# Hybrid block kernel: recurrent gates of two channel tiles placed later on TensorE, and one tile's output matrices moved from GpSimd to VectorE

### Which function is being tuned?

```python
# gates and recurrence, in both directions, on the convolved xr (512 channels, blocks of 64)
r = sigmoid(einsum('blhi,hij->blhj', xb, w_r) + b_r)
i = sigmoid(einsum('blhi,hij->blhj', xb, w_i) + b_i)
a = exp(-LRU_C * r * softplus(-lam))
u = sqrt(-expm1(2.0 * log_a)) * (i * xc)
h = associative_scan(linear, (a, u))
o_lru = gelu(gr) * (h_f + h_b)
# state space: 32 groups of 16 channels, 64 complex states, in both directions
y = einsum('blgn,gcn->blgc', hr, c_re) - einsum('blgn,gcn->blgc', hi, c_im) + d_skip * u
# mixer
mixed = sum_k sigmoid(gate_k) * (branch_k @ w_branch_k);  x = x + mixed @ w_out
```

### What does the change do?

In `EARLY` the gates of tile 1 move behind the projection u3, the chunk turn X0 and the projection gr1, and the gates of tile 2 behind the projection gr2. The order of weight slabs follows the list, so u3 becomes slab 8 and gr1 slab 9. VectorE makes the forward half of tile 1's output matrices as well, just ahead of the lag kernels of tile 0, and GpSimd keeps tiles 2 and 3.

```diff
--- before.py
+++ after.py
@@ -102,8 +102,8 @@
 
 EARLY = [("P", ("xr", 0)), ("P", ("xr", 1)), ("P", ("xr", 2)), ("P", ("xr", 3)), ("C", 0), ("P", ("u", 0)),
          ("G", 0), ("P", ("gr", 0)), ("H", 0), ("P", ("u", 1)), ("P", ("u", 2)),
-         ("G", 1), ("P", ("gr", 1)), ("H", 1), ("P", ("u", 3)), ("X", 0), ("P", "k"), ("W", 0), ("U", 0), ("X", 1),
-         ("G", 2), ("P", ("gr", 2)), ("U", 1), ("S", 0), ("X", 2), ("H", 2), ("P", "v"), ("W", 1), ("D", 2), ("U", 2), ("X", 3),
+         ("P", ("u", 3)), ("X", 0), ("P", ("gr", 1)), ("G", 1), ("H", 1), ("P", "k"), ("W", 0), ("U", 0), ("X", 1),
+         ("P", ("gr", 2)), ("G", 2), ("U", 1), ("S", 0), ("X", 2), ("H", 2), ("P", "v"), ("W", 1), ("D", 2), ("U", 2), ("X", 3),
          ("P", ("gr", 3)), ("U", 3), ("S", 1), ("G", 3), ("P", ("q", 0)), ("V", 0), ("W", 2), ("D", 3), ("H", 3),
          ("P", ("q", 1)), ("S", 2), ("P", ("q", 2)), ("W", 3), ("P", ("q", 3)), ("S", 3), ("A", 0),
          ("P", ("g", 1, 0))]
@@ -731,10 +731,9 @@
                     pool.sem_inc(pool_pass, 1)
 
             pool.wait_ge(full["big"], BIG.index(("pv", KT - 1)) + 1)
-            for ct in range(1, CT):
+            for ct in range(2, CT):
                 b = ct % 2
-                if ct >= 2:
-                    pool.wait_ge(full["big"], BIG.index(("y1", ct - 2, 1)) + 1)
+                pool.wait_ge(full["big"], BIG.index(("y1", ct - 2, 1)) + 1)
                 tv = [t.rearrange("p (g j c) -> p g j c", g=4, j=L + 1) for t in (tmpC, tmpD)]
                 power_up, c_of = output_factors(0, ct)
                 link(nc.gpsimd.tensor_tensor(tv[0], power_up(0), c_of(0), MUL))
@@ -745,7 +744,7 @@
                 link(nc.gpsimd.tensor_tensor(tmpC, tmpC, tmpD, ADD))
                 nc.gpsimd.tensor_scalar(cp[:, b, 1].rearrange("p g m -> p (g m)"), tmpC, -1.0, None,
                                         MUL).then_inc(cp_ready, 1)
-                pool.wait_ge(cp_ready, ct)
+                pool.wait_ge(cp_ready, ct - 1)
 
             pool.wait_ge(full["tp"], TP.index(("y3", CT - 1)) + 1)
             pool.dma_start(g2b, norm2_g.partition_broadcast(P)).then_inc(late_in, 16)
@@ -1009,8 +1008,8 @@
                 branch(1, d)
             def ssm_kernels(ct):
 
-                if ct:
-                    pe.wait_ge(cp_ready, ct)
+                if ct >= 2:
+                    pe.wait_ge(cp_ready, ct - 1)
                 pe.wait_ge(cp_back, ct + 1)
                 pe.wait_ge(bbd_ready, 2 * ct + 2)
                 for name, d, off in (("kf", 0, 0), ("kb", 1, C)):
@@ -1907,6 +1906,8 @@
                         rest_of(("p", 0, d // 2))
                     for step, ct in SSM_STEPS.get((b, d), []):
                         if step == "K":
+                            if ct == 0:
+                                output_matrices_back(1, (0,))
                             lag_kernels(ct)
                             if (b, d) == (0, 2):
                                 rest_of(("g", 0, 2))
```

### What did one profiled run look like?

The page is one execution under the profiler, slowest core; times in us unless marked ns, Lnnn a source line. Parts: engine busy times, 40 slices in busy tenths (PEclk is TensorE's granted clock), DMA queues, the critical chain, the costliest instruction groups (busy, mean ns, idle before and its releaser), DMA issues.

```text
span 789.8 us, 10566 instructions
## 1 busy us (share of the span) xinstructions
PE 695.0 (88%) x3642; PEld 509.3 (64%) x3642; DVE 474.3 (60%) x800; ACT 350.6 (44%) x523; POOL 306.6 (39%) x407
## 2 busy tenths in 40 slices
PE   2999499988899999959999999999878999999940
PEld 2877367776676768747877777455675676666610
DVE  4799745784756569755642256112684777766617
ACT  5337468654665552113424431112253566655403
POOL 2495625443777778854600200000251233323100
PEclk9899799999999999979999999999897999999985
DMA  8431131202111222323243793010719999999436
GB/s 239 90 100 54 54 80 27 55 27 81 54 53 32 76 80 80 88 60 94 58 103 96 222 338 126 0 54 27 203 55 326 371 343 324 343 342 346 155 120 255
DMA packets 113682, 111.21 MB, mean 141 GB/s; under 512 B 15651, under 2 KB 101823, under 8 KB 113576
## 3 DMA queue, kind: packets, MB, share of 16 engines
q1 hardware_dynamic: 106944, 100.15, 40.3%
q0 software_dynamic: 6144, 9.95, 3.9%
q10 hardware_dynamic: 552, 0.56, 0.2%
HBM read 103.96 MB, written 12.66 MB: 148 GB/s over the span
## 4 chain that ended last, share of the span: by engine, by line
PE 48%; DVE 13%; issue 12%; POOL 10%; DMA 7%; SPq 6%; ACT 2%; POOLq 1%; DVEq 0%
PE big L847 7%; PE big L1107 7%; PE big L849 7%; PE big L848 7%; PE big L1194 4%; SPq L603 4%; POOL X L725 4%; POOL X L729 3%; PE tp L828 3%; PE big L1042 2%; SPq L607 2%; DMA r<-in_moe_w 2%; PE sc L1171 2%; PE sc L1172 2%; PE sc L1173 2%
## 5 line engine op out<-in xcount | busy, mean ns | idle before, releaser
L847 PE MATMUL big<-hnh,wh 128*128 128x512 f32 x336 | 136.3, 406 | 11.7 <-ACT r L1331 10.4
L848 PE MATMUL big<-hnl,wh 128*128 128x512 f32 x336 | 132.9, 396 | 0.0
L849 PE MATMUL big<-hnh,wl 128*128 128x512 f32 x336 | 132.9, 395 | 0.0
L492 DVE TENSOR_TENSOR wl<-wraw,wh 128x1024 fp32r<-128x1024 f32 x52 | 69.9, 1345 | 47.1 <-ACT wh L1272 45.9
L1272 ACT ACTIVATE wh<-wraw 128x1024 fp32r<-128x1024 f32 x58 | 60.6, 1052 | 58.9 <-PE big L849 28.8
L847 PEld LDWEIGHTS big<-hnh,wh 128*128 128x128 f32 x336 | 64.4, 192 | 33.5 <-issue 16.8
L849 PEld LDWEIGHTS big<-hnh,wl 128*128 128x128 f32 x336 | 64.2, 191 | 14.0
L848 PEld LDWEIGHTS big<-hnl,wh 128*128 128x128 f32 x336 | 64.4, 192 | 12.7
L1194 PE MATMUL big<-r,late 128*128 128x512 f32 x128 | 58.2, 597 | 4.2 <-DMA r<-in_moe_w 2.7
L1107 PE MATMUL big<-r,mix 128*128 128x512 f32 x128 | 57.8, 597 | 1.8 <-DVE mix L1804 1.5
L1171 PE MATMUL sc<-w13h,xgTh 128*128 128x512 f32 x128 | 53.7, 419 | 2.0 <-DVE xgTl L2084 1.9
(11 more groups left out here) (332 smaller groups left out, 1486.1 us busy)
## 6 DMA issues: line engine op xcount, KB each, us to landing
r<-in_moe_w SPq DMA_DIRECT2D x32, 1024.0 KB, 13.6
wraw<-in_w_in SPq DMA_DIRECT2D x38, 512.0 KB, 3.8
h<-in_moe_w SPq DMA_DIRECT2D x8, 1024.0 KB, 12.2
act<-in_moe_w SPq DMA_DIRECT2D x8, 1024.0 KB, 12.9
wraw<-in_w_branch SPq DMA_DIRECT2D x8, 512.0 KB, 4.2
r<-in_w_out SPq DMA_DIRECT2D x8, 512.0 KB, 7.8
r<-in_x SPq DMA_DIRECT2D x4, 512.0 KB, 6.3
wraw<-in_w_in SPq DMA_DIRECT2D x8, 256.0 KB, 3.5
```

The lines of the kernel that those rows point to most:

```text
L492: tensor_tensor(wl[:, m % 2, :], wraw[:, m % WR, :], wh[:, m % 2, :].bitcast(f32), SUB).then_inc(lo_done(m)[0], 1)
L847: mmul(bank[:, :], w[0][:, k, :], rhs[0][:, k, :], start=(k == 0), stop=False)
L848: mmul(bank[:, :], w[0][:, k, :], rhs[1][:, k, :], start=False, stop=False)
L849: ins = mmul(bank[:, :], w[1][:, k, :], rhs[0][:, k, :], start=False, stop=(k == ks - 1))
```

### What were the times without the change?

| | before |
|---|---|
| median of 3 runs | 791.02 us (788.67 to 791.97) |
| the profiled execution | 791.52 us, span 789.8 us |
| mean granted TensorE clock | 0.954 |
| TensorE matmul busy | 695.0 us, 88% |
| VectorE busy | 474.3 us, 60% |
| ScalarE busy | 350.6 us, 44% |
| GpSimd busy | 306.6 us, 39% |

### Did it help?

Change in run time: +1.0%.

The changed kernel takes 797.96 us (median of 6 runs, 796.20 to 801.17) against 790.64 us before (6 runs, 788.67 to 791.97): a ratio of 1.0101, 95% interval 1.0084 to 1.0119. That is slower by about 1%.

What follows compares the result with a forecast made beforehand. It took TensorE as nearly full to the scan's end, held at the moved gates by ScalarE's program order, and output products by the turned states; -0.3 + 5 - 2.5, about +2.2 us on 791.0, gave 793 us, range 785 to 799.

Steps and rivals of the forecast that it cites:

- the sum: Whole kernel: -0.3 us early, +5 us from the new order, -2.5 us from the output matrices, about +2.2 us on 791.0.
- The wait of 10 us near 80 us: TensorE before the projection after tile 1's gates: 10.38 us, going over from bank to slab's low half, gaining 0.3 us.
- The cost of the new order: Transposes waiting for ScalarE's gate stages: 2.3 us before tile 0's input matrices, 3 before tile 2's second chunk turn, some 5 stay.
- The new output matrices: Lag kernels of tile 1 lose their 8.83 us GpSimd wait; products then await turned states, gaining 2.1, perhaps 3 us.
- side paths: Early part stays even and second change gives 4 us: 787 us, or 784 if the reorder saves part of the 10 us wait.
- The same: Whole kernel: the outcome of no change in time, chance 0.5, against 0.22 for faster and 0.28 for slower.

### Why the sum was too small: the waits without the clock behind them

**The cause.** The kernel became slower because the new order brings ScalarE's gate work up against short transposes, which need ScalarE to empty one of two banks about every 0.7 us. Before, TensorE had three projections between the gate products of tile 1 and the transposes of tile 0's input matrices, and one between the gate products of tile 2 and the transposes behind them. Now one projection is left behind tile 1's, which covers the sigmoids and exponentials (102.28 to 109.87 us) but not the square root (to 112.25), and none behind tile 2's. TensorE waits 3.24 and 2.90 us at the two places, where it had waited 1.25 + 0.29 us and not at all, and runs on at the lower clock afterwards.

Three runs show it. With the order alone the kernel takes 797.20 us against 790.90, with the order for tile 1 alone 794.83. With the whole change, but just the outputs that those turns wait for (tile 0's input matrices, tile 1's turned tokens) written by VectorE instead of ScalarE, it takes 792.26 us against 791.94 for the kernel before on that chip, where the changed kernel has 797.96 against 790.64. In that last run the waits are 0.35 and 1.93 us, the granted clock stays at 1.00 over both places, and the stretch from TensorE's resumption near 87 us to the last copy of chunk inputs is 97.0 us without the gate products, against 104.5 in the changed kernel and 96.5 before. The same two outputs moved to VectorE in the kernel before made it slower (798.22 us), so writing them there isn't a gain in itself; they stood at other places of VectorE's order in that run, and the turn waited 2.74 us for them. What the waits cost apart from the clock behind them no run separates; the split below is read from the profiles.

**The wait of 10 us near 80 us: right.** The prediction said that it would not be saved but go over to the low half of the slab that now stands there, for a gain of 0.3 us. TensorE resumed at 87.11 us, released by the low half, with 3.65 us of gate products still to do, against 90.54: an equivalent of 90.76, a loss of 0.2. Such differences are below what one profile can tell (with the output matrices alone changed, and this stage as before, TensorE resumed at 89.34). VectorE's recurrence of tile 0 sets that time in both orders; freeing the bank helps nothing.

**The cost of the new order: the step that failed, by size.** The prediction put 2.3 us ahead of the input matrices and 3 ahead of the second chunk turn of tile 2, 5 in all. From TensorE's resumption to the last copy of chunk inputs (the GpSimd scan follows it) the kernel before took 187.02 - 90.54 = 96.5 us, the changed one 195.30 - 87.11 - 3.65 = 104.5, so 8.1 us more. The waits were sized about right: 1.7 us more at the first place, 2.9 at the second, 4.6 together. The rest is the clock. The turns between the first wait and the next projection took 4.5 us instead of 3.1 (without the 0.29 us wait already counted), that projection 6.8 instead of 5.7, the turn behind the second wait 0.5 more, and the projection behind it 6.6 instead of 5.5: 4.1 us. Against this, the two projections right behind the long wait near 80 us took 12.7 us instead of 13.4, as the clock rose sooner there. That leaves 3.4 us for the clock, and 4.6 + 3.4 is 8.0 of the 8.1. The sum of the prediction had waits and no clock. The Trainium skill, TensorE: Matmul & The Clock Gate, "Why this matters for your kernels", advises against idle gaps between bursts of matmuls because the engine drops back; this trace agrees, with 0.68 around a wait of 3.24 us, and 1.00 around one of 1.25 us in the kernel before.

**The new output matrices: right in mechanism, open in size.** The prediction was that the 8.83 us wait for GpSimd goes, that the output products then wait for the turned states behind a slab, and that VectorE's extra work pushes that slab by 2.1 us: a gain of 2.5. The wait went; the products wait 4.80 us for the turned states; the first store of step M came at 331.97 us instead of 329.52 with the order alone, 2.0 later when both are counted from the last copy of chunk inputs. Alone this change measured 1 to 2 us (788.91 us against 790.90, ratio 0.9987). With the new order in place it gave nothing that could be measured (797.96 us with it, ratio 1.0101; 797.20 without, ratio 1.0076, and the intervals overlap), and the output products started at 350.47 us with it and at 350.50 without.

The profiles of all eight kernels show what its worth hangs on. Counted from the start of the lag kernels of tile 0, the output products start 24.5 to 25.0 us later in the three kernels with this change. In the five without it they start 28.3 and 28.5 us later where the scan on GpSimd took 143.6 us, and 25.2 us later where it took 139.3 to 141.1. So the change takes some 3.5 us out of this stretch when the scan is long, and 0.2 to 0.7 when it is short, as in the profile with the order alone, where the wait for GpSimd was only 5.70 us. The prediction took the 8.83 us of one profile as given.

**How the time adds up in the profiles.** To the last copy of chunk inputs +8.3 us; from there to the output products 155.2 us instead of 158.6, so -3.4; the output products themselves, of which more run at the lower clock, 8.4 instead of 6.9, so +1.5 (7.2 with the output matrices alone); the rest -0.3. Together +6.1 us, the difference of the spans. The -3.4 can't be put down to the second change alone: the order alone shows 155.6, by its shorter scan.

**What stays open.** The scan on GpSimd, from the last copy of chunk inputs to its last step, took 143.6 us before, 145.5 after, 141.1 with the order alone and 140.4 with tile 1 alone, and 139.3 to 146.0 over the eight kernels. The steps are the same; how they fall against VectorE's work differs. Why they differ this way wasn't tried, and it is worth some 3 us in either direction, more than the second change measured. Tile 2's share (2.4 us by difference of the two runs) wasn't measured by itself.

The time of 797.96 us is inside the range of 785 to 799, near its end, and that is partly luck: the sum gave 2.2 us more than before where 7.3 were measured, its side paths led only to faster times, and nothing in it gives the upper end. "The same" was called the likeliest case; a loss of 1.0% is that only if differences under 2% count as none, as it stands clear of the scatter of the runs.

### What carries over to other kernels?

When a job is moved on one engine in a list that several engines share, see what then stands behind it: a long job hides the consumer's work, short jobs with few buffers wait for it. Price such a wait with the slower clock behind it, which here was 3.4 us on 4.6 us of waits. And before a wait is to be moved away, ask what else becomes ready at the same time: here the slab's low half, ready 4 us ahead of the bank, cost with the gate products still to do what the bank had cost.

### What did the runs show of the hardware?

TensorE's clock fell after waits of 3.24 and 2.90 us amid busy stretches, and, in the kernel before with the two outputs moved to VectorE, after one of 2.74 us (mean 0.66 between 114 and 124 us). It did not fall after 1.25 us in the kernel before itself, nor after 1.93 us in the changed kernel with these outputs moved. But with the square root put off on ScalarE it fell behind the same 1.25 and 0.29 us among the same transposes (mean 0.53 between 113 and 116 us). So the length of the last wait alone doesn't say whether it falls.

VectorE's operations took longer beside a busy GpSimd, and not only a little. The same multiplication of the recurrence, tile 0 and tile 1, in the changed kernel:

```profile
78.74 2.17 DVE L1755 TENSOR_TENSOR r<-r 128x1024 f32<-128x1024 f32 x1
...
113.53 1.23 DVE L1755 TENSOR_TENSOR r<-r 128x1024 f32<-128x1024 f32 x1
...
75.40:87.10 11.70, 0.04 (x1) 0.00 (x0) 11.60 (x7) 1.54 (x2) 11.23 (x7) 0.70 0.00 0
```

At 78.74 us, with GpSimd busy for 11.23 of 11.70 us (the last line, laid out as the stretches above), it takes 2.17 us; at 113.53, with GpSimd idle from 91.23 to 116.32 us, 1.23. With the two outputs moved to VectorE, tile 1's own multiplication fell beside a busy GpSimd and took 2.02 us. The Trainium skill, GPSIMD Engine Reference, "Specifications", says that GpSimd's access to SBUF is shared with VectorE, in contention with instructions that have two SBUF inputs; this one has two. The wait of 10 us near 80 us is probably made in part by this; as an estimate, the first four operations of the recurrence took 8.4 us for tile 0 and 4.9 for tile 1 in this trace, 3.5 us apart.
